# Banks in rotation, gate input in column tiles, and a shifted chunk loop in a hybrid decoder layer

## What was changed

Eight banks rotate one by one for the head loop (`nb`), with evictions by chunk. Three matmuls of the gate input write different 32-row strips of one bank. The first loop, paced by the blocks of x, also computes four value tiles, and the ring loads three slabs before x and the rest after block 11. The memory slabs are spread between the units of heads 2 and 3. In the chunk loop the masked scores, the decayed keys and their transposes are made one chunk ahead. In cross-attention the transposes and the fillers are moved, and the sample transposes of a head go into the next one. The square sums ahead of the FFN are shared out anew, and the last projection has chunks of 392, 392 and 308 columns, its adds on GpSimd and its norms later.

```diff
-CLAST = [(0, 448), (448, 896), (896, 1092)]
+CLAST = [(0, 392), (392, 784), (784, 1092)]
...
+            ok = [x for x in [self.head] + list(range(self.units)) if x + u <= self.units
+                  and not any(x < b and a < x + u for (a, b) in self.live.values())]
+            if not ok:
                 return
+            at = ok[0]
...
+                         ("wg2", [96, 512], BF16), ("g1T", [96, 364], BF16), ("g1Tp", [96, 340], BF16), ("sp0", [128, 1024], BF16),
...
-    CORD = ['KKFKKVVFVV', 'KFKKFKVFVVFV', 'KFKKFKVFVVFV', 'KKFKKVVFVV']
+    CORD = ['KKFKKFVVVV', 'KKFKKFVVFVVF', 'KKFKKFVVFVVF', 'KKFKKFVVVV']
     FORD = ['qq', 'qwqw', 'qwqw', 'ww']
...
+    ring.limit = 3
     ring.pump()
+    with nc.allow_non_contiguous_dma(reason="small constant loads"):
+        for c in range(3):
+            S.load('pool', wg2[32 * c:32 * c + 16, :], wg2_d)
+        S.load('pool', smask[:, :], cb_d[:, 384:384 + NT])
...
+    ring.limit = 1 << 30
+    S.after('pool', RA[:, 11, :])
+    ring.pump()
+    with nc.allow_non_contiguous_dma(reason="small constant loads"):
+        S.load('pool', identb[:, :], cb_d[:, 0:128])
+        S.load('pool', maskC[:, :], cb_d[:, 128:256])
+        S.load('pool', mask0[:, :], cb_d[:, 256:384])
     ik, wk = ring.get()
+    iv0, wv0 = ring.get()
+    iq0, wq0 = ring.get()
+    BK = [pa[:, 0, :], pa[:, 1, :], pa[:, 2, :], pb[:, 0, :], pb[:, 1, :], pb[:, 2, :], pc[:, :], pd[:, :]]
+
+    def g1_k(bank, xf, k, chunks):
+        S.mms([(bank[32 * c:32 * c + 16, 0:b - a], wg1[:, k, :], xf(k)[:, a:b], k == 0, k == KC - 1) for c, (a, b) in enumerate(chunks)])
+
+    def g1_out(bank, dst, row, chunks):
+        for c, (a, b) in enumerate(chunks):
+            r_ = slice(32 * c, 32 * c + 16)
+            TT(dst[r_, :], bank[r_, 0:b - a], row[r_, a:b], MUL)
+
     for k in range(KC):
-        unit_k(pa, lambda kk: wg1[:, kk, :], xa, k, k == 0, k == KC - 1, ncol=16)
-        unit_k(pb, lambda kk: wk[:, kk, :], xa, k, k == 0, k == KC - 1)
-    stats([acc0], C3, [pc, pd], lnb, rstd)
-
-    def rcols(row, tiles, c0):
-        S.mms([(pd[0:n, i:i + 1], row[0:1, a:a + n], onesf[0:1, 0:1], True, True) for i, (a, n) in enumerate(tiles)])
+        g1_k(BK[0], xa, k, C3)
+        S.mms([(BK[1 + ci][:, 0:b - a], wk[:, k, :], RA[:, k, a:b], k == 0, k == KC - 1) for ci, (a, b) in enumerate(C3)])
+        S.mms([(BK[4 + t // 2][:, (t % 2) * 256:(t % 2 + 1) * 256], RA[:, k, TILES[1 + t][0]:TILES[1 + t][0] + 128], wv0[:, k, :],
+                k == 0 and t % 2 == 0, k == KC - 1) for t in range(4)])
+    stats([acc0], C3, [BK[7], BK[6]], lnb, rstd)
...
+    ROT = [6, 7, 0, 4, 5, 1, 2, 3]
+    rot = [0]
+
+    def nb():
+        rot[0] += 1
+        return BK[ROT[(rot[0] - 1) % 8]]
+
+    def gate(h, gT, chunks, dst, n):
         w = n // 3
-        S.mms([(pset[:, ci, 0:b - a], wg2[:, h * 128:(h + 1) * 128], gT[:, a:b], True, True) for ci, (a, b) in enumerate(chunks)])
-        A_(t3(dst[:, 0:n]), v3(pset, w), AF.Exp, scale=-1.0, bias=negb[:, h:h + 1])
+        bks = [nb() for _ in range(3)]
+        for ci, (a, b) in enumerate(chunks):
+            r_ = slice(32 * ci, 32 * ci + 16)
+            S.mms([(bks[ci][:, 0:w], wg2[r_, h * 128:(h + 1) * 128], gT[r_, :], True, True)])
+            A_(dst[:, a:b], bks[ci][:, 0:w], AF.Exp, scale=-1.0, bias=negb[:, h:h + 1])
         A_(dst[:, 0:n], dst[:, 0:n], AF.Ln, scale=1.0, bias=1.0)
 
     def scan(dst, m, src):
...
+    def fm(w, xf, chunks, out, n=128):
+        bks = [nb() for _ in range(3)]
+        for ci, (a, b) in enumerate(chunks):
+            S.mms([(bks[ci][:, 0:b - a], w[:, k, :], xf(k)[:, a:b], k == 0, k == KC - 1) for k in range(KC)])
+        for ci, (a, b) in enumerate(chunks):
+            out(bks[ci][:, 0:b - a], a, b)
...
+    vo = lambda h: (lambda t: vt[:, t, h * 256:(h + 1) * 256])
+    b56 = nb()
+    v_mms(b56, wv0, RA, TILES, 5)
+    rcols(rstd, TILES, 0, nb())
+    g1_out(BK[0], g1T, rstd, C3)
+    v_evict(BK[4], TILES, 1, 0, vo(0))
+    v_evict(BK[5], TILES, 3, 0, vo(0))
+    gate_main(0)
+    v_evict(b56, TILES, 5, 0, vo(0))
+    for ci, (a, b) in enumerate(C3):
+        k_out(0)(BK[1 + ci][:, 0:b - a], a, b)
+    rot[0] = 0
     pre_chunks(2)
...
+    for p in (7, 0):
+        tl = TILES[p:p + 2] if p else TILES[0:1]
+        bk = nb()
+        v_mms(bk, wv0, RA, tl, 0)
+        v_evict(bk, tl, 0, p, lambda t, p=p: vo(0)(p + t))
+    pre_chunks(2)
+    fm(wq0, xa, C3, q_out(0))
     ring.free(iq0)
-    gate_main(1, pb)
-    pre_chunks(3)
-    v_main(0, wv0, 4, 8)
+    gate_main(1)
...
+    bg = nb()
+    for k in range(KC):
+        g1_k(bg, xpa, k, C3P)
+    stats([acc0], C3P, [nb(), nb()], rstdp, rstdp)
+    bkp = [nb() for _ in range(3)]
+    for ci, (a, b) in enumerate(C3P):
...
     for h in (2, 3):
-        ik, wk = ring.get()
         k_main(h, wk)
-        unit(pb, lambda k: wk[:, k, :], xpa, chunks=C3P)
-        TT(t3(khTp[:, :]), v3(pb, 340), t3(scr[3][:, 0:NP]), MUL)
+        mem_slab()
+        k_pre(wk)
         ring.free(ik)
         mem_slab()
+        iq, wq_ = ring.get()
+        fm(wq_, xa, C3, q_out(h))
+        ring.free(iq)
         kh_T()
+        if h < 3:
+            gate_main(h + 1)
         mem_slab()
-        q_main(h)
+        iv, wv_ = ring.get()
+        v_main(h, wv_, 0, 4)
         if h < 3:
-            gate_main(h + 1, pb)
+            gate_pre(h + 1)
+        else:
+            early()
         mem_slab()
+        v_main(h, wv_, 4, 9)
+        mem_slab()
+        v_pre(wv_, 0, 4)
+        if h == 3:
+            khat_T(68)
+        mem_slab()
+        v_pre(wv_, 4, 8)
+        ring.free(iv)
         if h < 3:
-            gate_pre(h + 1, pa)
-        iv, wv_ = ring.get()
-        v_main(h, wv_, 0, 6)
-        v_main(h, wv_, 6, 9)
-        v_pre(wv_)
-        ring.free(iv)
+            ik, wk = ring.get()
         mem_slab()
         S_pre(h)
-        mem_slab()
-        mem_slab()
     assert mem_n[0] == 16
...
     cur = 1
     for ci in range(1, 9):
         c0 = 68 + 128 * (ci - 1)
-        for h in range(4):
-            TS(khT[:, h, :], kt[:, h, c0:c0 + 128], expL[:, h, ci - 1:ci], MUL)
-        fill(1)
-        p2()
-        khat_T(128)
-        fill(1)
-        AT(c0, 128, maskC)
-        fill(1)
         for b_ in range(8):
             h, vc = b_ // 2, b_ % 2
             o = pb[:, b_ // 4, (b_ % 4) * 128:(b_ % 4 + 1) * 128]
@@ -953,13 +1050,20 @@
                    (o, Sbb[cur][:, h, vc * 128:(vc + 1) * 128], qt[:, h, c0:c0 + 128], False, True)])
         ds_mm(khat, 128, ci)
         p2 = post(c0, 128, False)
+        if ci < 8:
+            AT(c0 + 128, 128, maskC, pc)
         st_upd(Sst, ci - 1)
-        AC(Sbb[1 - cur], Sst[:, :, :])
+        if ci < 8:
+            AC(Sbb[1 - cur], Sst[:, :, :])
+            khT_chunk(ci + 1)
         cur = 1 - cur
         fill(2)
+        p2()
+        if ci < 8:
+            fill(1)
+            khat_T(128, pd)
+            fill(2)
     S.store('sp', o_gla_p.rearrange("p (h v) -> p h v", h=4), Sst[:, :, :])
...
         cnt = dict(K=0, V=0, F=0, q=0, w=0)
-        trq = None
+        trq = []
         for o in CORD[h]:
             if o == 'F':
                 f = FORD[h][cnt['F']]
                 fill_slab(f, h, cnt[f])
                 cnt['F'] += 1
                 cnt[f] += 1
+                if cnt['K'] == 4 and cnt['V'] == 0:
+                    sample_tr()
+                    while trq:
+                        trq.pop(0)()
             elif o == 'K':
                 n = cnt['K']
                 cnt['K'] += 1
-                t_ = scores(n)
+                if n in (2, 3):
+                    trq.pop(0)()
+                trq.append(scores(n))
                 kgroup(n)
                 if n == 3:
                     sample_probs()
-                if trq is not None:
-                    trq()
-                trq = t_
+                if n == 0:
+                    while late:
+                        late.pop(0)()
             else:
                 n = cnt['V']
                 cnt['V'] += 1
-                if n == 0:
-                    trq()
-                    sample_tr()
                 pv(2 * n)
                 vgroup(n)
                 pv(2 * n + 1)
-        S.mms([(pd[0:32, :], PTs[:, mc, 528:560], mvb[:, mc, h * 512:(h + 1) * 512], False, mc == 1) for mc in range(2)])
-        AC(Osb[:, :], pd[:, :])
-        S.trs([(pcb[:, dc * 128:(dc + 1) * 128], Osb[:, dc * 128:(dc + 1) * 128], identb[:, :]) for dc in range(4)])
-        for dc in range(4):
-            AC(RB[:, 4 * h + dc, 0:64].rearrange("p (g i t) -> p g i t", g=4, i=4), packed(pcb[:, dc * 128:(dc + 1) * 128]))
-        AC(RB[:, 4 * h:4 * h + 4, 64:68], pcb[:, 0:512].rearrange("p (c u) -> p c u", c=4)[:, :, 16:20])
+                if n == 3:
+                    S.mms([(pd[0:32, :], PTs[:, mc, 528:560], mvb[:, mc, h * 512:(h + 1) * 512], False, mc == 1) for mc in range(2)])
+                    AC(Osb[:, :], pd[:, :])
+
+        def osb_T(h=h):
```

(137 more changed lines are left out.)

163 lines of the change are left out of this document (75 added, 88 removed).

## What the kernel has to compute

```python
def mixer(xn, conv_prev, s0, w_in, conv_w, w_gate2, b_gate, gla_norm, w_out):
    bg, cg, vc, q, k, v, r, g1 = split(xn @ w_in)
    yc, conv_new = causal_conv(cg * vc, conv_prev, conv_w)
    conv_out = bg * yc
    z = g1 @ w_gate2 + b_gate                       # g1 has 16 columns, z 4 heads of 128
    logf = log_sigmoid(z) / 16
    o, s_new = gla_chunked(q * 128**-0.5, k, v, logf, s0)   # S_t = f_t S_{t-1} + k_t^T v_t, o_t = q_t S_t
    o = rmsnorm(o, gla_norm) * silu(r)
    return concat([conv_out, o]) @ w_out, conv_new, s_new

def cross_attn(hn, mk, mv, w_q, w_o):
    p = softmax(einsum('bthd,bmhd->bhtm', hn @ w_q, mk) * 512**-0.5)    # 4 heads, 256 memory rows
    return einsum('bhtm,bmhd->bthd', p, mv) @ w_o

h = x + mixer(rmsnorm(x)); h = h + cross_attn(rmsnorm(h), mem)
h = h + (silu(causal_conv(rmsnorm(h) @ w_g) + b) * (rmsnorm(h) @ w_u)) @ w_d ; y = rmsnorm(h)
```

## The kernel as it stood

| | us |
|---|---|
| time, median of 3 runs | 2300.02 (2292.56 to 2512.44) |
| profiled execution, time / span | 2290.52 / 2289.4 |
| PE busy | 2051.2 (90%) |
| DVE busy | 946.1 (41%) |
| ACT busy | 484.2 (21%) |
| POOL busy | 263.4 (12%) |
| mean granted TensorE clock, the 8 cores | 0.953 to 0.958 |

### One profiled run, no edit

How to read it: one execution, slowest core, us unless ns; L and a number is a source line. 1 busy time by engine, 2 the same in 40 slices (tenths; PEclk the granted TensorE clock), 3 DMA queues, 4 the chain that set the end, 5 groups by cost and what they waited for, 6 DMA issues and landing times.

```text
span 2289.4 us, 33324 instructions; the slowest of 8 cores (2266.9 to 2289.4 us)
## 1 busy us (share of the span) xinstructions
PE 2051.2 (90%) x13822; PEld 1305.2 (57%) x13822; DVE 946.1 (41%) x1410; ACT 484.2 (21%) x786; POOL 263.4 (12%) x254
## 2 busy tenths in 40 slices
PE   3888899788889998789887999999999999999994
PEld 1566677555556665455443566666666666666643
DVE  3633211344555332245456354433433433433456
ACT  4634222221221221111115201101101101100131
POOL 1000000001001100000003111101201201211221
PEclk9899999898999999999888999999999999999997
DMA  9323946775124943979884333344443333444414
GB/s 242 127 67 54 160 89 107 165 191 147 35 49 93 233 74 67 162 140 165 144 155 80 57 67 67 71 74 74 74 74 69 66 70 72 74 74 74 73 50 141
DMA packets 45269, 233.18 MB, mean 102 GB/s; under 512 B 4784, under 2 KB 11456, under 8 KB 25280
## 3 DMA queue, kind: packets, MB, share of 16 engines
q0 software_dynamic: 24080, 170.34, 42.8%
q1 hardware_dynamic: 21040, 60.71, 8.0%
HBM read 378.40 MB, written 22.96 MB: 175 GB/s over the span
## 4 chain that ended last, share of the span: by engine, by line
PE 78%; DMA 9%; DVE 5%; ACT 4%; issue 3%; POOL 0%; SPq 0%; DVEq 0%; ACTq 0%; POOLq 0%
PE pa L154 43%; PE pb L154 27%; PE pd L154 4%; PE pc L154 4%; DMA s_stg<-x_all 2%; DMA s_s0b<-state_gla 1%; DVE s_RH L400 1%; DMA o_mv<-s_ostg 1%; DMA s_ws<-w_xo 1%; DMA s_ws<-w_xq 1%; DVE s_RH L388 1%; ACT s_scr L381 1%; DMA s_ws<-w_xk 1%; DVE s_scr L579 1%; DVE s_t L400 1%
## 5 line engine op out<-in xcount | busy, mean ns | idle before, releaser
L154 PE MATMUL pa<-s_RA,s_ws 128*128 128x364 bf16 x4656 | 762.0, 323 | 14.0 <-DVE s_RH L388 5.3
L154 PEld LDWEIGHTS pa<-s_RA,s_ws 128*128 128x128 bf16 x4656 | 457.6, 99 | 293.5 <-issue 31.1
L154 PE MATMUL pb<-s_RA,s_ws 128*128 128x364 bf16 x2256 | 371.8, 321 | 12.3 <-DVE s_gs L396 4.9
L154 PE MATMUL pa<-s_RB,s_ws 128*128 128x364 bf16 (+2 forms) x2112 | 347.8, 321 | 16.4 <-DMA s_ws<-w_xo 6.1
L154 PEld LDWEIGHTS pb<-s_RA,s_ws 128*128 128x128 bf16 x2256 | 219.3, 98 | 152.6 <-issue 25.2
L154 PEld LDWEIGHTS pa<-s_RB,s_ws 128*128 128x128 bf16 x2112 | 206.1, 98 | 145.4 <-issue 25.5
L154 PE MATMUL pb<-s_RB,s_ws 128*128 128x364 bf16 (+2 forms) x1536 | 255.4, 321 | 17.8 <-DVE s_RH L388 15.2
L388 DVE TENSOR_TENSOR s_RH<-pa,s_RH 128x364 f32<-128x364 f32 (+3 forms) x224 | 161.8, 725 | 132.2 <-PE pa L154 122.2
L154 PEld LDWEIGHTS pb<-s_RB,s_ws 128*128 128x128 bf16 x1536 | 149.9, 98 | 112.5 <-issue 25.0
L388 DVE TENSOR_TENSOR s_gs<-pb,s_rstdf 128x1092 f32<-128x1092 f32 x43 | 55.7, 1295 | 261.9 <-PE pb L154 261.9
L400 DVE SCALAR_TENSOR_TENSOR s_cc<-s_gs,s_cf,s_cc 128x1027 f32<-128x1027 f32 (+3 forms) x176 | 125.2, 771 | 69.0 <-ACT s_cc L381 68.7
(11 more groups left out here) (284 smaller groups left out, 1574.2 us busy)
## 6 DMA issues: line engine op xcount, KB each, us to landing
s_ws<-w_fgu POOLq DMA_DIRECT2D x44, 1024.0 KB, 8.1
s_ws<-w_fd POOLq DMA_DIRECT2D x22, 1024.0 KB, 8.2
s_ws<-cache_mem_k POOLq DMA_DIRECT2D x16, 1024.0 KB, 14.6
s_ws<-cache_mem_v POOLq DMA_DIRECT2D x16, 1024.0 KB, 14.1
s_ws<-w_conv POOLq DMA_DIRECT2D x8, 1536.0 KB, 12.5
s_stg<-x_all SPq DMA_DIRECT2D x8, 1092.0 KB, 24.2
s_RH<-x_all SPq DMA_DIRECT2D x16, 546.0 KB, 26.2
s_ws<-w_xk POOLq DMA_DIRECT2D x8, 1024.0 KB, 12.0
```

Of the source, the lines that this page charges most:

```text
L154: last = pe.matmul(o, lhsT=l, rhs=r, start=st, stop=sp, skip_group_check=True)
```

## A guess before measuring

PE was taken to set the time almost everywhere (2051 of 2290 us), gains coming from idle time and clock. Terms of 14, 4, 40 and 5 sum to 63 us off 2300, about 2237 us, range 2200 to 2272.

## On the chip

| | before | after |
|---|---|---|
| time, median | 2302.57 us | 2223.21 us |
| profiled execution, time | 2290.52 us | 2222.16 us |
| spans of the cores, median | 2279.6 us | 2211.8 us |
| PE busy, slowest core | 2051.2 us | 2015.6 us |

The account below looks back on a forecast made before the run.

Parts of the forecast that it names:

- Middle: Head loop, chunk loop and cross-attention: rotation, earlier chunk work and moved transposes take back about a quarter of 168 idle us, 40.
- Start: First wait, 22.7 us: about 8 us from 2 MB of weights moved behind x; with four value tiles, 14 together.
- Transposes in cross-attention: Moved transposes, with 18.3 us of waits behind the copies to PT, counted within the 40 us of Middle.
- way to the other side: Weight loads, not banks, hold cross-attention and head loop: Middle gives 5 to 10 us, time about 2268; within 2%, chance 0.29.
- Gate input: 12.9 us for 48 matmuls; strips may overlap, this set hides under the load; 4 us from the later one's similar work.
- End: Last stage: most of 15.7 us of waits for sums goes, but last chunk is 308 columns, not 196; 5 us net.

## Afterwards

### Why the prediction was right, and which of its terms were mis-sized

The prediction was 2237 us (2200 to 2272) from a sum of 63 us; measured were 2223.21 us and a ratio of 0.9664. The mechanism was right: PE was held up by the work of the other engines, and the change took such waits away. Several of the terms were of the wrong size, in both directions: the middle gave more than was predicted and the start less. That the sum came out close is in part luck, as these errors partly cancel.

**The main cause.** It is the chunk loop. Before, the masked scores and decayed keys of a chunk were made in the chunk that uses them, on a DVE that had fillers and the last chunk's norm in front of them. Making them a chunk earlier took those waits away. PE stood idle 22.6 of 188 us there and had a granted clock of 0.92; after, 3.3 of 156 us at 1.00. The new chunk loop alone in the old kernel gave 31 us (ratio 0.9864) and shortened that stretch from 187.7 to 158.3; taking it out of the new one brought 23.2 us and the old waits back. Two things share in it. One wait, 6.1 us, was for keys of the tile ahead of the loop, which now has filler matmuls ahead of it. And all four waits of more than 3 us (6.15, 5.80, 4.77 and 3.70) fell beside a product on GpSimd, during which DVE was held up for 2.1, 2.2, 1.3 and 2.2 us (see the last section). These products are still there after the change, but only the wait of 2.2 us that both kernels have lies behind one. No run took this share apart from the order.

**Middle, 40 us predicted, 61 measured.** This term was mis-sized. It took a quarter of 168 idle us without looking at which waits sat in which stage, so that the chunk loop (31.8 us) got no term of its own, and it named the clock but put no us to it: in the chunk loop 12.7 of the 32 us are nearly the same matmuls at a higher clock. The other parts were the head loop 15.5, the output projection up to the first scores 2.3, cross-attention with its output projection 18.3, less 7.2 in the sample loop. With the banks of the head loop in sets again the sample loop began 7 to 11 us later, so the rotation is about half of the head loop's 15.5 or more. Some 7 of the 15.5, by the estimate from the length of 32 such matmuls (3.66 us), are value tiles that were moved to the start, less the 3.5 us by which the wait behind the first sum grew.

**Transposes in cross-attention.** The prediction took the 18.3 us of waits for the copies to PT as gain that is to be had. They went (3.7 left), but putting the old order back cost only 2 to 5 us, since with the new order PE waits for loads: those waits rose from 11.0 to 19.7 us, and were 7.8 with the old order in the new kernel, with the queues busy 0.91 of the stage (0.88 before). The prediction's way to the other side, that loads hold this stage, was right for this one part. What it missed beside it is the new split of the sums of squares ahead of the FFN, which it did not mention. Behind the last value group the kernel before takes 73.3 us and the new kernel with the old cross-attention 60.4; PE's waits there for the residual sums on DVE fell from 17.1 to 9.2 us. That these 13 us come from the split is argued from this; no run put the split back alone.

**Start, 14 us predicted (8 for the loads, 6 for four value tiles), 2.7 measured at the first sum.** The value tiles pay only behind the first sum, so their share is in the head loop, by the estimate above about 7 less 3.5 us. The whole term is then some 6 us. Two mistakes. Holding back the weights of head 1 brings x earlier by 2 to 4 us, not 8, and with them ahead of x again the sample loop started at 407.9 us, no later than in the kernels that hold them back (405.9 to 409.7). And value tiles that are moved into the wait for x are gone from where they filled the next wait: behind the first sum PE now waits 9.6 us for the eviction of a value tile, where it waited 6.1 before.

**Gate input, 4 us predicted.** The mechanism is shown: three strips take 0.33 us, three matmuls into three banks 0.63. For the earlier tokens the 48 matmuls were busy 7.1 us before and 4.7 after on core 2, but they now run while their input still arrives (105.6 to 121.9 us), so what they save in time there was not measured by itself.

**End, 5 us predicted, 8.8 measured.** The place was right, the wait only in part: with all adds on GpSimd most of the 15.7 us of waits for the sums was to go, and 10.2 are left, at the last sum. What went is the wait at the sum before it, and the idle time and slow clock around it: in the last 78 us up to the last sum PE was idle 21.6 us before the change, and 14.3 of 77 after it, and in the last stretch up to that sum (42 and 37 us) the clock was 0.73 and is 0.89. With the old chunks and the old split of the adds the step to the last sum went back from 997.2 to 1008.9 us and the tail from 14.9 to 12.3. That the longer last chunk costs something at the very end was rightly seen (3.2 us); the gain ahead of it was put too low, as the clock had no term.

**Open.** The sample loop became 7.2 us longer in the median of the cores, and in every kernel with the new head loop (133.8 to 135.8 us, against 126.6 and 127.3 with the old one). On core 2 a wait of 11.3 us for w_conv appears there, while the waits for the state copies fall from 14.4 to 5.0. It is not that the loop begins earlier and meets weights that can't come sooner: with the banks in sets, a core that began the loop at 423.0 us, about as late as the kernel before (424.1), waited 14.4 us for w_conv. What the rows show is a later issue: the first w_conv load went out 52.2 us into the loop before and 64.2 after. The new order of the ring's units may be the reason; no run took it apart.

### What to carry to other kernels

Read idle time by stage and not as a share of the span, and put the clock's loss in that stage beside it: behind each wait of about 5 us the next matmuls also ran slower (a granted clock of 0.50 for the 4.2 us behind one of them), and removing the waits paid twice (19.3 us idle and 12.7 us clock). When one engine waits some us for an operation of under 1 us, look at what stands ahead of that operation in its engine's order; making it a step earlier is worth more than making it faster (0.67 us of a wait of 4.77 here). Look at what GpSimd does at that moment, too. A wait removed in a stage whose queues are busy 0.9 can be given back to the loads, as here in cross-attention, and filler work moved to one hole can widen the hole it came from.

### What the runs showed of the hardware that I had not expected

Two kinds of DVE operation were held up while GpSimd had a product of its own (2.5 us, two inputs in SBUF). The first is a product with both inputs in SBUF: s_RB<-s_osb,s_RB of 128x1024 took 2.48 us at 598.65 us, inside and behind a GpSimd product of 597.57 to 600.05, and 1.23 us when GpSimd was idle. The second is the scaling of the keys, four operations of 128x128, before at a time with GpSimd busy and at one without:

```profile
631.08 2.97 DVE L396 TENSOR_SCALAR s_khT<-s_kt,s_expL 128x128 bf16<-128x128 bf16 x4
631.32 2.51 POOL L388 TENSOR_TENSOR s_RB<-s_t,s_t 128x1092 bf16<-128x1092 f32 x1 [4.71 <-DVE s_khT L396]
634.19 0.59 PE L164 MATMUL pd<-s_identb,s_khT 128*128 128x128 bf16 x4 [5.80 <-DVE s_khT L396]
648.15 0.73 DVE L396 TENSOR_SCALAR s_khT<-s_kt,s_expL 128x128 bf16<-128x128 bf16 x4
616.63 1.23 DVE L388 TENSOR_TENSOR s_RB<-s_osb,s_RB 128x1024 bf16<-128x1024 f32 x1
```

In these rows the held operation ends only once GpSimd's has ended: the keys 0.22 us behind it, the product 1.08 us, close to its whole length of 1.23. So it looks stopped and not slowed. DVE operations that read one of their inputs from PSUM, as the state updates of 128x256, kept their 0.86 us inside such a product. PE's longest wait for the keys of a chunk, 5.80 us, has 2.2 us of this in it, and the wait of 4.77 us for the masked scores 1.25.

The Trainium skill, GPSIMD Engine Reference, in its table under Specifications, says that the SBUF interfaces are shared with VectorE, with contention for DVE instructions that have two SBUF inputs or run in a 2-port mode. The rows of the product agree; in which mode the keys were scaled no row shows.
